# Two prompt tiles and the sample tokens share each weight as it first arrives

### What is the reference?

```
h   = RMSNorm(x);  q,k,v,g,B,C,hc = split(h @ w_in)          # w_in 1024 x 3584
ret = silu(g) * HeadRMSNorm(Retention_chunkwise(rot(q), rot(k), v))   # state carried over the chunks
cnv = B * dwconv3_causal(C * hc)
x   = x + RMSNorm(concat[ret, cnv] @ w_out)                   # w_out 1024 x 1024
h   = RMSNorm(x)
f   = (gelu(dwconv3_causal(h @ w_up)) * (h @ w_gate)) @ w_down   # d_ff = 4096
x   = x + RMSNorm(f)
outputs: y of the prompt (4096 frames) and of the sample (16 frames), both states, four convolution caches
```

### Which lines change?

The tiles are put in groups: tiles 1, 2 and 0 together, then 3 to 8 one by one. `mixer` and `ffn` take a group, and each loaded slab, chunk or group of weights is used by all tiles of the group before its buffer is free. The second tile of the group has its q, k, v, gate and convolution tensors in buffers that are idle in that stage (`act`, `f_acc`, the FFN's work buffers), and in the joint FFN `act` grows by the mixer's q, k and kte buffers, and tile 1's sums lie in `slab`. `alias` adds the waits between the two uses of such memory. The mixer of tile 3 has no FFN beside it; from tile 4 on the interleaving is as before. In the joint stages the tokens' up and gate projections go into one small bank per group of 8 chunks, and their down projection has the weights as the stationary operand with 16 columns moving. Casts of weights are divided evenly between VectorE and ScalarE, the order of the slabs is 2, 0, 1, 3, and the loads are issued earlier. In the last down projection of the first prompt tile of a group, four sums are held open so that 7 of 8 chunks can run before the eighth is there, and the last tile's final norm is done in halves.

```diff
+    def alias(self, old, new):
+        deps = set()
+        for k in old:
+            if k in self.last_w:
+                deps.add(self.last_w[k])
+            deps.update(self.readers.get(k, ()))
+            deps |= self.pend.get(k, set())
+        for k in new:
+            self.pend[k] = self.pend.get(k, set()) | deps
...
+    zB = ffb[:, 0:2056].rearrange("p (j c) -> p j c", j=4)
+    b4 = lambda q: actf[:, q * 2048:(q + 1) * 2048].rearrange("p (h c) -> p h c", h=4)
+    qT_B, kT_B, kte_B = b4(0), b4(1), b4(2)
+    v_B = f_accf[:, 2048:3072].bitcast(BF16).rearrange("p (s c) -> p s c", s=4)
+    gs_B = f_accf[:, 3072:4096].bitcast(BF16).rearrange("p (s c) -> p s c", s=4)
+    f_accA = slab.rearrange("p a k c -> p (a k c)").bitcast(F32).rearrange("p (s c) -> p s c", s=4)
...
     def stage_f32(src, nbytes, lead):
-        n = NSTG + 1 + NWUG if wide[0] else NSTG + 1
-        k = nxt("stg", n)
+        k = nxt("stg", 7)
         if k < NSTG:
             ap, res = stg[:, k], [("stg", k)]
-        elif k == NSTG:
-            ap, res = x_sb[:, 8, :], [("x", 8)]
-        else:
-            q = k - NSTG - 1
+        elif phase[0] == "M0":
+            q = k - NSTG
             ap = wug[:, q].rearrange("p u k j -> p (u k j)").bitcast(F32)
             res = [("wug", q, u, kc) for u in range(2) for kc in range(8)]
+        else:
+            q = k - NSTG
+            if q < 2:
+                ap = (v_sb, gs)[q].rearrange("p s c -> p (s c)").bitcast(F32)
+            else:
+                ap = zf[:, (q - 2) * 1024:(q - 1) * 1024]
+            res = [("stg", k)]
...
-                         "act" if kc % 3 == 2 else "dve")
+                         "act" if kc % 2 else "dve")
...
+        for gi, g in enumerate((2, 0, 1, 3)):
+            sl = load_slab(i, g, 70.0 if gi == 0 else (50.0 if gi == 1 else 25.0))
+            for tl in tls:
+                for s in range(tl["ns"]):
+                    if gi == 0:
+                        norm(tl, s)
+                for s in range(tl["ns"]):
+                    m = tl["msz"][s]
+                    hT = tl["hT"]
+                    pq, RB = pm_bank()
...
-                                 [("wug", sl, u, kc), ("wug", sl + 1, u, kc)], 256, pfw(kc), "dve")
+                                 [("wug", sl, u, kc), ("wug", sl + 1, u, kc)], 256, pfw(kc), "act" if kc % 2 else "dve")
...
-            cast(wdn[:, cc, :], sa, sr, [("wdn", cc)], 1024, None, "act")
+            cast(wdn[:, cc, :], sa, sr, [("wdn", cc)], 1024, None, "act" if cc % 2 else "dve")
...
+        banks = [(pF[k], ("pf", k)) for k in range(4)]
+        if joint:
+            banks += [(pM[k], ("pm", k)) for k in range(2)]
...
+        def down_dec(g):
+            RD = ("pm", 2)
+            op("pe", [lambda e, cc=cc, n=n: e.matmul(pM[2][:, n * 16:(n + 1) * 16], lhsT=wdn[:, cc, n * 128:(n + 1) * 128], rhs=dt_act[g % 2][:, cc, :],
+                                                     start=(g == 0 and cc == 0 and n == 0), stop=(g == 3 and cc == 7), skip_group_check=True)
+                      for cc in range(8) for n in range(8)],
...
+            for tl in prompts:
+                hT, hk = tl["hT"], tl["hk"]
+                aslot[tl["t"], c] = nxt("act", nslot)
...
+            if dec:
+                dec_chunk(c, sl)
             if cc == 0 and g > 0:
-                down(g - 1)
+                for tl in prompts:
+                    down(tl, g - 1, False)
+                if dec:
+                    down_dec(g - 1)
...
+    groups = [tiles[:3]] + [[tl] for tl in tiles[3:]]
     wide[0] = True
-    mixer(tiles[0])
+    mixer(groups[0])
     wide[0] = False
...
+    phase[0] = "F0"
+    ffn(groups[0])
...
+    mixer(groups[1])
+    for n in range(1, len(groups)):
+        ffn(groups[n])
+        if n + 1 < len(groups):
+            mixer(groups[n + 1])
...
+    span = {"init": (-200.0, 1.0), "rot": (70.0, 20.0), ("M", 0): (0.0, tot[("M", 0)])}
+    at = tot[("M", 0)]
+    span[("F", 0)] = (at, tot[("F", 0)])
+    at += tot[("F", 0)]
+    span[("M", 1)] = (at - 25.0, tot[("M", 1)])
+    at += tot[("M", 1)] - 25.0
```

More of the change, by code:

```diff
@@ L68, in add @@
             deps.update(self.readers.get(w, ()))
+        for k in list(reads) + list(writes):
+            if k in self.pend:
+                deps |= self.pend[k]
+        for w in writes:
+            self.pend.pop(w, None)
         for r in reads:
@@ L384, in build_program @@
     op("dve", lambda e: e.tensor_copy(out=cvec[:, 0:108], in_=pF[1][:, 0:108]), [("pf", 1)], [("cv1",)], 0.25)
-    op("dve", lambda e: e.tensor_copy(out=z_s[:, :, 0:2], in_=cvec[:, 108:116].rearrange("p (r j) -> p j r", r=2)),
-       [("cv2",)], [("z_s", j) for j in range(4)], 0.2)
+    op("dve", lambda e: e.tensor_copy(out=zh_s, in_=cvec[:, 108:116].rearrange("p (r j) -> p j r", r=2)),
+       [("cv2",)], [("zh_s", j) for j in range(4)], 0.2)
     op("dve", lambda e: e.tensor_copy(out=halo_s, in_=cvec[:, 116:180].rearrange("p (r c) -> p c r", r=2)),
@@ L485, in build_program @@
         else:
             base = (t - 1) * TT
-            tl = dict(t=t, nt=TT, ns=4, msz=[128] * 4, tab0=1 + (t - 1) * 4,
+            tl = dict(t=t, nt=TT, ns=4, msz=[128] * 4, tab0=1 + (t - 1) * 4, i=max(0, t - 2),
                       xsrc=[xp[base + s * 128: base + (s + 1) * 128, :] for s in range(4)],
[L489 to L494, removed]
-        else:
-            tl["slots"] = [(4 * np_ + s) % 8 for s in range(4)]
+                      ydst=[yp[base + s * 128: base + (s + 1) * 128, :] for s in range(4)], st=0, sx="",
+                      z=z, zk="z", zh=zh, zhk="zh", cs=cs, csk=("cs",), qT=qT, kT=kT, kte=kte, v=v_sb, gs=gs)
@@ new lines, in mixer @@
+        first = i == 0
+        for tl in tls:
+            for s in range(tl["ns"]):
+                if first:
+                    ld = {1: 80.0 if s == 0 else 62.0 - s, 2: 44.0 - s, 0: 39.0}[tl["t"]]
+                else:
+                    ld = 30.0 - s
+                m = tl["msz"][s]
+                dma(xa(tl["slots"][s])[:m, :], tl["xsrc"][s], [], [("x", tl["slots"][s])], ("x", tl["slots"][s]), m * 4096, lead=ld)
+            if not first:
+                tab0 = tl["tab0"]
+                dma(cs, rot_s[:, tab0:tab0 + 4], [("rot_s", n) for n in range(tab0, tab0 + 4)], [("cs",)], ("cs",), 4 * 65536, lead=20.0)
@@ new lines, in mixer @@
+        for gi, g in enumerate((2, 0, 1, 3)):
+            sl = load_slab(i, g, 70.0 if gi == 0 else (50.0 if gi == 1 else 25.0))
+            for tl in tls:
+                for s in range(tl["ns"]):
+                    if gi == 0:
+                        norm(tl, s)
+                for s in range(tl["ns"]):
+                    m = tl["msz"][s]
+                    hT = tl["hT"]
+                    pq, RB = pm_bank()
+                    op("pe", [lambda e, k=k, s=s, m=m, pq=pq, sl=sl, hT=hT: e.matmul(pq[:m, :], lhsT=hT[:, k, s * 128:s * 128 + m], rhs=slab[:, sl, k, :],
+                                                                                     start=(k == 0), stop=(k == 7)) for k in range(8)],
+                       [tl["hk"][s]] + rslab(sl), [RB], 8 * C_MM)
+                    if g in (0, 1):
+                        qk(tl, s, g, pq, RB)
+                    elif g == 2:
+                        op("act", lambda e, pq=pq, m=m, d=tl["v"][:m, s, :]: e.activation(out=d, in_=pq[:m, :], func=AF.Copy), [RB], [(tl["kv"], s)], c_act(512))
+                    else:
+                        hi = nxt("hc", 2)
+                        op("act", lambda e, pq=pq, m=m, hi=hi: e.activation(out=hc_sb[:m, hi, :], in_=pq[:m, :], func=AF.Tanh, scale=0.5), [RB], [("hc_sb", hi)], c_act(512))
+                        op("dve", lambda e, pq=pq, m=m, hi=hi, d=tl["gs"][:m, s, :]: e.scalar_tensor_tensor(out=d, in0=hc_sb[:m, hi, :], scalar=1.0, in1=pq[:m, :],
+                                                                                                        op0=ALU.add, op1=ALU.mult), [RB, ("hc_sb", hi)], [(tl["kg"], s)], 0.72)
@@ L668, in ret_a @@
             nx = 1 - ctr["sbf"] % 2
[L669 to L672 removed]
+            op("pe", [lambda e, h=h: e.matmul(sc_[:m, h * 128:h * 128 + m], lhsT=kT_[:, h, cols], rhs=qT_[:, h, cols], start=True, stop=True) for h in range(H)],
+               [(tl["kk"], s), (tl["kq"], s)], [RSC], 4 * C_TR)
+            op("pe", [lambda e, h=h: e.matmul(kv_[:, h * 128:(h + 1) * 128], lhsT=kte_[:m, s, h * 128:(h + 1) * 128], rhs=v_[:m, s, h * 128:(h + 1) * 128],
+                                              start=True, stop=True) for h in range(H)], [(tl["ke"], s), (tl["kv"], s)], [RKV], 4 * C_TR)
             scv = sc_[:m, :].rearrange("p (h c) -> p h c", h=H)[:, :, :m]
@@ L679, in ret_a, with ret_b_part @@
                                                                            op0=ALU.mult, op1=ALU.add), [("S", st, h), RKV], [("S", st, h)], 0.28)
-            op("dve", lambda e: e.tensor_copy(out=S_bf[:, nx], in_=S2[:, st]), [("S", st, h) for h in range(H)], [("S_bf", nx)], 0.35)
```

(163 more changed lines are left out.)

450 lines of the change are left out of this document (267 added, 183 removed).

### Where does the old version spend its time?

The page is one execution under the profiler, slowest core; times in us unless marked ns, Lnnn a source line. Parts: engine busy times, 40 slices in busy tenths (PEclk is TensorE's granted clock), DMA queues, the critical chain, the costliest instruction groups (busy, mean ns, idle before and its releaser), DMA issues.

```text
span 2208.9 us, 29725 instructions; the slowest of 8 cores (2177.9 to 2208.9 us)
## 1 busy us (share of the span) xinstructions
PE 2032.5 (92%) x10630; PEld 951.7 (43%) x10630; DVE 1331.2 (60%) x2523; ACT 927.1 (42%) x1858; POOL 487.0 (22%) x1087
## 2 busy tenths in 40 slices
PE   4679988789999689999999999999999999999997
PEld 2334343334544344444444444444444444444443
DVE  6767467664656565456754674556654674567455
ACT  3534354334444234443444444434454344434423
POOL 5123021121331232121412122211412132211000
PEclk9868799989999799999999999999999999999998
DMA  8989888878434696434644454335544454334432
GB/s 264 296 254 251 255 264 270 288 257 309 143 135 161 210 319 225 158 134 154 232 144 152 153 200 146 130 118 189 190 153 162 153 189 165 139 123 172 153 124 107
DMA packets 120180, 422.08 MB, mean 191 GB/s; under 512 B 10088, under 2 KB 44992, under 8 KB 105056
## 3 DMA queue, kind: packets, MB, share of 16 engines
q1 hardware_dynamic: 120032, 420.17, 56.4%
HBM read 366.19 MB, written 53.94 MB: 190 GB/s over the span
## 4 chain that ended last, share of the span: by engine, by line
PE 82%; DVE 7%; DMA 6%; ACT 2%; issue 1%; POOL 1%; SPq 0%; POOLq 0%; DVEq 0%; ACTq 0%
PE pF L830 37%; PE pF L805 21%; PE pM L622 10%; PE pM L659 7%; PE pM L753 4%; DMA wug<-wug_s 2%; PE pT L577 1%; DVE wug L537 1%; DVE act L841 1%; PE pT L596 1%; DMA stg<-w_up 1%; DMA slab<-slab_s 1%; DVE slab L537 1%; DMA stg<-w_gate 1%; DVE acc L836 1%
## 5 line engine op out<-in xcount | busy, mean ns | idle before, releaser
L830 PE MATMUL pF<-hT,wug 128*128 128x512 bf16 x4096 | 947.9, 387 | 35.6 <-DVE wug L537 29.1
L830 PEld LDWEIGHTS pF<-hT,wug 128*128 128x128 bf16 x4096 | 400.4, 99 | 517.9 <-issue 48.8
L805 PE MATMUL pF<-wdn,act 128*128 128x512 bf16 (+1 forms) x2112 | 491.3, 388 | 27.1 <-DVE act L841 25.1
L833 ACT ACTIVATE up_sb<-pF 128x512 f32<-128x512 f32 (+1 forms) x288 | 158.4, 550 | 456.1 <-PE pF L830 451.8
L836 DVE SCALAR_TENSOR_TENSOR acc<-up_sb,cvec,acc 128x512 f32<-128x512 f32 (+1 forms) x288 | 207.2, 720 | 233.3 <-ACT acc L835 232.4
L805 PEld LDWEIGHTS pF<-wdn,act 128*128 128x128 bf16 (+1 forms) x2112 | 207.4, 99 | 285.7 <-issue 59.8
L841 DVE TENSOR_TENSOR act<-pF,gl 128x512 bf16<-128x512 f32 (+1 forms) x288 | 181.6, 631 | 145.4 <-ACT gl L840 121.3
L840 ACT ACTIVATE gl<-acc 128x512 bf16<-128x512 f32 (+1 forms) x288 | 167.3, 581 | 189.3 <-DVE acc L838 188.6
L622 PE MATMUL pM<-slab,hT 128*128 128x512 bf16 x960 | 234.9, 393 | 7.6 <-DVE slab L537 5.6
L811 DVE TENSOR_TENSOR f_acc<-f_acc,pF 128x512 f32<-128x512 f32 (+1 forms) x198 | 135.6, 685 | 143.8 <-PE pF L805 143.8
L838 DVE SCALAR_TENSOR_TENSOR acc<-up_sb,cvec,acc 128x512 f32<-128x512 f32 (+1 forms) x288 | 205.5, 714 | 6.0
(11 more groups left out here) (200 smaller groups left out, 1913.0 us busy)
## 6 DMA issues: line engine op xcount, KB each, us to landing
wug<-wug_s SPq DMA_DIRECT2D x256, 512.0 KB, 4.2
slab<-slab_s SPq DMA_DIRECT2D x72, 1024.0 KB, 6.5
wdn<-wdn_s SPq DMA_DIRECT2D x32, 2048.0 KB, 8.9
x_sb<-xp SPq DMA_DIRECT2D x32, 512.0 KB, 10.9
wug_s<-wug SPq DMA_DIRECT2D x32, 512.0 KB, 8.9
yp<-x_sb SPq DMA_DIRECT2D x32, 512.0 KB, 10.0
stg<-w_up SPq DMA_DIRECT2D x24, 512.0 KB, 7.0
stg<-w_gate SPq DMA_DIRECT2D x24, 512.0 KB, 7.9
```

Source lines behind the costliest of these rows:

```text
L805: op("pe", [lambda e, cc=cc, hs=hs, m=m, cols=cols, pd=pd: e.matmul(pd[:m, :], lhsT=act[:, aslot[g * 8 + cc], cols], rhs=wdn[:, cc, hs], s ...
L830: op("pe", [lambda e, k=k, sl=sl, u=u, pp=pp: e.matmul(pp[:, :nt], lhsT=wug[:, sl, u, k, :], rhs=hT[:, k, :nt], start=(k == 0), stop=(k == ...
L833: op("act", lambda e, upv=upv, PU=PU: e.activation(out=upv[:, 2:2 + nt], in_=PU[:, :nt], func=AF.Copy), [RU, RUP], [RUP], c_act(nt))
```

### How long did it take before?

| | before |
|---|---|
| median of 3 runs | 2225.42 us (2202.02 to 2227.95) |
| span of the profiled execution, slowest core | 2208.9 us |
| spans of the other cores | from 2177.9 us |
| TensorE (PE) busy | 2032.5 us, 92% |
| VectorE (DVE) busy | 1331.2 us, 60% |
| ScalarE (ACT) busy | 927.1 us, 42% |
| GpSimd (POOL) busy | 487.0 us, 22% |
| bytes moved | 422.08 MB, 191 GB/s over the span |

### Faster or slower?

The kernel now needs 3.7% less time.

The changed kernel takes 2135.23 us (median of 4, 2115.03 to 2138.41); the kernel before took 2213.72 us (median of 4, 2197.40 to 2227.95). The ratio is 0.963, 95% interval 0.953 to 0.973: faster by 3.7%, about 80 us. The forecast was 2095 us; the range up to 2145 us holds the result, but the gain is about 60% of the 130 us forecast.

A forecast was written before the change was run, and what follows sets the result against it. Transfers of float32 weights bind the start, with TensorE waiting for casts. Joint mixer 193, joint FFN 395 and third mixer 90 make 678 us, gaining 122; the tail gains 5: profiled 2209 becomes about 2082, plus 16 some 2095 us, range 2050 to 2145.

The forecast's parts named there:

- 122 in the start: Start with tiles 1, 2, tokens and third mixer: TensorE loses 99 us instead of 221, so 122 us are gained.
- The start is bound by transfers and casts: First 550 us: DMA share 0.87 at 270 GB/s, TensorE busy 441 us, waiting 25.2 us for casts of wug alone.
- The way to a loss that the prediction named: Joint FFN: casts and two tiles' evictions make a chunk pair 26 us instead of 16, costing 150 us or more, near 2240.
- The joint mixer: Tiles 1 and 2 together: 193 us, 2 x 77 plus 39 of startup and chains; TensorE binds, transfers need 133.
- the joint FFN: Tiles 1, 2 and tokens: 395 us, 2 x 166 plus 30 for tokens' matmuls and 33 for cast waits; transfers need 280.
- The third mixer alone: Tile 3's mixer without an FFN beside it: 90 us net, against 77 us for a tile's mixer matmuls.
- The 16 us that the prediction put between the profiled execution and the timed median: Whole kernel: timed median lies 16 us above the profiled execution, so about 2082 us becomes some 2095.
- The steady tiles: Last down projection: splitting it gains some 5 us of the tail.
- The tokens: Token tile before: 20 us or more by waits for wug and x; in the joint FFN: 30 us of small matmuls.

### Why the gain came, and why it was smaller than forecast

**The main cause.** The measured gain is 79 us (2213.72 to 2135.23), and it comes from three savings, the second of which was largely given back. Unless said otherwise, times are those of the last store of tile 3, as the median over the cores. (1) The 16 sample tokens no longer have a pass of their own over the weights. Leaving the tokens out takes 93 us from the kernel before (1046 to 953) and 59 from the changed one (991 to 932, cores at the full clock), so the change saves about 34 of them (30 if the two cores at 0.81 in the kernel before are left out); with their FFN moved inside tile 3's and nothing else changed, the kernel before gained 38. (2) Tiles 1 and 2 share the arriving float32 weights. With the tokens left out of both kernels, the start of the changed one is 61 us shorter once the mixer of tile 3 is freed of its waits for memory (953 to 892), and only 21 with them (932): that mixer, which has nothing beside it now, gives 40 us back. The 61 us are those of the sharing together with the even division of the casts between VectorE and ScalarE and the earlier loads; these were not tried apart. (3) Tiles 4 to 8 take 1115 us instead of 1143. The 34 and 21 us make 55, the gain of the two cores that kept a full clock (1046 to 991); that they add up is no check, since the same four times stand in both. The other six cores lose about 20 us of it to a lower granted clock, so the median core gains 36 us in the start and 28 behind it. At the slowest core of the two profiled executions, 2208.9 and 2136.8 us, it is 43 and 29. The forecast for these two was 122 in the start and 5 behind it.

**The start is bound by transfers and casts: right.** The prediction took the start for bound by the float32 weights, their transfer and their casts, and expected TensorE to gain work for each arrival. In the first 550 us the DMA share fell from 0.87 to 0.63 while TensorE executed 2990 instructions instead of 2123, and 25.2 us of waiting for cast chunks disappeared. The total moved fell from 422 to 352 MB. How much of that is the sharing and how much the even division of the casts is open. The way to a loss that the prediction named, VectorE and ScalarE loaded with casts and two tiles' evictions, did not come: from 230 to 350 us on core 4 they were busy 59% and 61% of the time, with TensorE at 96%.

**The joint mixer and the joint FFN, forecast at 193 and 395 us and so to end at 588: the sum right by luck, both terms off.** On core 4 the joint FFN's first matmul comes at 225 us and its last ends at 589. The joint mixer thus takes 32 us more than forecast: 39 us for startup and chains beside its matmuls were too few. The joint FFN takes 363, 32 less: the prediction gave it 33 us of waits on casts, and TensorE's waits from 225 to 600 us on that core are these, none of them on a cast:

```profile
PE pT L621 <- DVE hb L619: 3.9, 3, 2.5
PE pF L1016 <- DVE hT L625: 1.1, 1, 1.1
```

On core 5 the joint FFN ends at 591 us and on the six others at 607 to 611, which the forecast had no term for. The reason is the clock. Here are cores 0 and 4 of the same execution, 230 to 350 us, the granted clock being the third number from the end:

```profile
230.00:350.00 120.00, 116.36 (x644) 52.26 (x654) 58.82 (x107) 59.63 (x115) 15.60 (x48) 0.80 0.46 141
```

```profile
230.00:350.00 120.00, 115.64 (x761) 55.68 (x759) 70.89 (x130) 73.79 (x138) 16.68 (x58) 0.99 0.61 186
```

With the same busy time core 0 executes 117 fewer instructions, which at the 761 per 120 us of core 4 are 18 us. Its clock was at 0.81 in every 10 us from 200 to 350 us but one, with TensorE busy nearly throughout, and back at 1.00 from 360 us on, in the same stage. This is neither the 2.4 GHz of the steady tiles nor the 1.2 GHz (0.50) that the retention chain shows at 110 to 120 us. The Trainium skill, page "TensorE: Matmul & The Clock Gate", Part 1, names such a third state, 13/16 of the clock, as a limit on a die's peak current under dense matmuls; the 0.81 here agrees with that number. The page gives it to the whole die, and there the trace differs: of cores 4 to 7, which are one die, 6 and 7 are at 0.81 from 200 to 350 us and 4 at 0.99 from 230, and the measurement decides. The kernel before has it too, on two cores: cores 1 and 3 of one die, 160 to 240 us:

```profile
160.00:240.00 80.00, 75.67 (x385) 34.77 (x384) 55.81 (x130) 39.72 (x63) 21.43 (x42) 0.99 0.96 280
```

```profile
160.00:240.00 80.00, 80.00 (x346) 35.20 (x345) 52.39 (x121) 34.64 (x54) 20.81 (x40) 0.81 0.93 262
```

The changed kernel's time goes with it: in the one of its four executions where every core had a mean clock of 0.970 or more it took 2115.03 us, in the other three, with some cores at 0.958 to 0.965, 2133.79 to 2138.41. Why the six cores get it and the two do not stays open.

**The third mixer alone, forecast at 90 us net: this term failed.** The mixer of tile 3 was to take 90 us between the joint FFN and its own FFN. It took 152 us on core 0 and 144 to 152 on the others, for some 77 us of matmuls. The prediction counted the 77 us and a few waits. It left out that the slab buffers hold tile 1's sums until that tile's last norm has read them. On core 0 the joint FFN has ended at 610 us, the norm's last reading step runs until 614, and the first two slabs are issued behind it:

```profile
611.84 2.35 DVE L637 TENSOR_TENSOR x_sb<-x_sb,slab 128x1024 f32<-128x1024 f32 x2
614.32 0.95 SPq L364 DMA_DIRECT2D slab<-slab_s  x2
```

They share the transfers with a 2 MB load of down weights and the stores of two tiles, and TensorE stands for 16.8 us. A second slab costs 8.4 us, and three of the output projections, whose two banks are still being read, wait 3.0 to 3.6 us each, 10.0 in all. With the slabs in other buffers, loaded earlier, and more banks, and all else kept, the stretch took 90 us and the kernel 2087.19 us, 0.943 of before. Buffers and banks were not tried apart, and 9 of the 62 us come back as a later end of the joint FFN, where this mixer now begins. So 48 us between 2135 and 2087 are the price of these waits. The forecast of 2095 was missed by 40 us: this term and the clock, some 20 us at the slowest core, were short, and the steady tiles gave 24 us more than forecast. The 16 us that the prediction put between the profiled execution and the timed median weren't there either: 2136.8 and 2135.23.

**The steady tiles, forecast to gain 5 us at the tail: too small.** The changed kernel holds four sums of a tile's last down projection open over 7 of 8 chunks, so that TensorE needn't wait for the eighth. The prediction put this down as an affair of the tail, but the code makes it in every tile but the second. The wait that it shortens stood in the steady stretch of the trace before, 9.7 us in three waits from 1050 to 2000 us, and 4.9 with the split alone. Alone it takes 13 us from tiles 4 to 8 (1143 to 1130); another 15 us come with the remaining edits and are not assigned.

**The tokens, forecast at 20 us or more before and 30 after: both too small.** The prediction gave them 20 us or more of waits in the kernel before and 30 us of small matmuls in the changed one. They cost 93 us before and some 59 in the changed kernel. Of the 93, 38 are the FFN's own pass over 25 MB of weights, at a DMA share of 0.88 on core 3 from 740 to 850 us; so much came back when their FFN rode on tile 3's. In the changed kernel core 4 begins the joint FFN at 225 us and issues tile 2's last store at 604; without tokens it is 203 and 559. So 22 us of their price lie in the joint mixer and 23 in the joint FFN, the stage that the 30 us were meant for; the mixer's part was left out of the forecast. The rest, 6 us on this core, comes behind tile 2.

### What carries over to other kernels?

Price a stage that loses its partner by itself: list what its first instruction needs, and look where that memory is until then, since buffers lent to another stage come back only when that stage's last reader is done. A small batch that streams all weights for itself pays for the transfer (38 of 93 us here), so let it ride on a large one, but don't count it as free then: these 16 frames still cost some 59 us, on core 4 22 of 51 in the joint mixer. Check a forecast term by term, since two errors of 32 us cancelled here. And an edit meant for the tail may sit in a loop: look in the steady stretch for the wait that it removes.

### What did the runs show of the hardware?

The granted clock of one kernel differs between cores of the same execution: at 0.80 against 0.99 over 120 us, with TensorE busy 97% and 96% of the time, and the stage with that stretch in it ended 16 to 22 us later on the six cores at the lower clock than on the two others. The two took 2106.9 and 2113.5 us, the six 2127.2 to 2136.8. In the profiled executions of four kernels the 0.81 came, somewhere between 160 and 350 us, to neighbouring cores together: 2 and 3 in the kernel before, 6 and 7 in it with the tokens' FFN inside tile 3's, 0 to 3 and 6 and 7 in the changed kernel, 0, 1, 6 and 7 in that with the third mixer freed. It did not last: from 1000 to 2000 us all eight cores of the changed kernel were at 1.00, with TensorE busy 99% of the time.
